# A decoder block on eight cores: one conditional load moved in the SP queue, projection order, lags and residual steps changed

**Profile.** How to read it: one execution, slowest core, us unless ns; L and a number is a source line. 1 busy time by engine, 2 the same in 40 slices (tenths; PEclk the granted TensorE clock), 3 DMA queues, 4 the chain that set the end, 5 groups by cost and what they waited for, 6 DMA issues and landing times.

```text
span 1050.8 us, 17140 instructions; the slowest of 8 cores (1044.1 to 1050.8 us)
## 1 busy us (share of the span) xinstructions
PE 949.8 (90%) x4992; PEld 475.7 (45%) x4992; DVE 578.1 (55%) x1066; ACT 458.1 (44%) x832; POOL 261.4 (25%) x303
## 2 busy tenths in 40 slices
PE   4568887898999998899999989888899999999996
PEld 1224454565666664344444444333344444444443
DVE  5217657565343433365457866755366766665566
ACT  0225474666777773144544634644000555555000
POOL 4265442351231214264512322212000000000000
PEclk9869899999999999899999999999899999999998
DMA  9954101053223218873256744379331654551221
GB/s 131 155 89 82 36 17 42 22 81 64 33 53 60 51 32 169 142 181 90 87 123 142 151 101 99 73 201 143 82 127 60 158 73 74 79 80 21 81 101 61
DMA packets 42460, 95.76 MB, mean 91 GB/s; under 512 B 6592, under 2 KB 15296, under 8 KB 41728
## 3 DMA queue, kind: packets, MB, share of 16 engines
q0 software_dynamic: 22432, 52.37, 32.1%
q1 hardware_dynamic: 19936, 42.29, 11.9%
HBM read 125.89 MB, written 16.78 MB: 136 GB/s over the span
## 4 chain that ended last, share of the span: by engine, by line
PE 70%; DMA 9%; DVE 7%; issue 6%; POOL 4%; ACT 2%; SPq 1%; DVEq 0%; ACTq 0%; POOLq 0%
PE ps L419 70%; DMA wout<-wout 2%; DMA wv<-wv 2%; POOL P L439 2%; DVE cbuf L452 1%; SPq L416 1%; DMA ropeS<-ropeS 1%; DVE hT L439 1%; DMA xT<-xT 1%; DMA k<-kst 1%; DMA wd<-wd 1%; ACT cbuf L436 1%; DVE row L452 1%; PE ps L423 1%; ACT abuf L436 0%
## 5 line engine op out<-in xcount | busy, mean ns | idle before, releaser
L419 PE MATMUL ps<-x1T,wgu 128*128 128x512 bf16 x1408 | 314.3, 382 | 9.9 <-DVE hT L439 7.0
L419 PEld LDWEIGHTS ps<-x1T,wgu 128*128 128x128 bf16 x1408 | 138.0, 98 | 179.9 <-issue 18.9
L452 DVE SCALAR_TENSOR_TENSOR cbuf<-abuf,small,cbuf 128x512 f32<-128x512 f32 x176 | 144.4, 821 | 119.9 <-ACT cbuf L436 109.1
L436 ACT ACTIVATE PT<-ps 128x512 bf16<-128x512 f32 (+1 forms) x288 | 153.5, 573 | 98.1 <-PE ps L419 94.7
L419 PE MATMUL ps<-wd,hT 128*128 128x512 bf16 x704 | 155.6, 383 | 6.6 <-DMA wd<-wd 6.6
L419 PE MATMUL ps<-PT,Vp 128*128 128x256 bf16 (+1 forms) x584 | 106.8, 266 | 12.1 <-DVE PT L817 12.1
L419 PEld LDWEIGHTS ps<-wd,hT 128*128 128x128 bf16 x704 | 69.3, 99 | 92.6 <-issue 11.5
L419 PE MATMUL ps<-q,k 72*128 72x256 bf16 x576 | 107.8, 268 | 0.0
L436 ACT ACTIVATE abuf<-ps 128x512 f32<-128x512 f32 x88 | 52.4, 595 | 119.2 <-PE ps L419 119.2
L410 POOL DMA_DIRECT2D wgu<-wgu x44 | 24.0, 545 | 315.7 <-PE ps L419 313.9
L439 POOL TENSOR_TENSOR mix<-m,m 128x512 bf16<-128x512 f32 x32 | 42.2, 1320 | 169.4 <-DVE m L452 166.6
(11 more groups left out here) (100 smaller groups left out, 1042.3 us busy)
## 6 DMA issues: line engine op xcount, KB each, us to landing
wgu<-wgu POOLq DMA_DIRECT2D x44, 512.0 KB, 6.2
xres<-x SPq DMA_DIRECT2D x16, 512.0 KB, 5.0
x1s<-row SPq DMA_DIRECT2D x16, 512.0 KB, 2.6
row<-x1s SPq DMA_DIRECT2D x16, 512.0 KB, 7.0
out<-row SPq DMA_DIRECT2D x32, 256.0 KB, 2.0
wd<-wd POOLq DMA_DIRECT2D x22, 256.0 KB, 7.7
wga<-wg POOLq DMA_DIRECT2D x16, 256.0 KB, 5.0
wgp<-wg POOLq DMA_DIRECT2D x16, 256.0 KB, 6.0
```

The lines of the kernel that those rows point to most:

```text
L419: S.op("pe", lambda e: e.matmul(out, lhsT, rhs, start=start, stop=stop), reads=[lhsT, rhs], writes=[out])
L436: S.op("act", lambda e: e.activation(out=out, in_=in_, func=func, **kw), reads=rd, writes=[out])
L452: S.op(eng, lambda e: e.scalar_tensor_tensor(out=out, in0=in0, scalar=scalar, in1=in1, op0=op0, op1=op1), reads=rd, writes=[out])
```

**Timings so far.**

| | before |
|---|---|
| time, median of 3 runs | 1053.4 us (1052.93 to 1054.4) |
| time of the profiled execution | 1052.57 us |
| its span (slowest core) | 1050.8 us |
| spans of the 8 cores | 1044.1 to 1050.8 us |
| TensorE matmuls busy | 949.8 us (90%) |
| VectorE / ScalarE / GpSimd busy | 578.1 / 458.1 / 261.4 us |
| granted TensorE clock, mean of that core | 0.966 |
| TensorE busy, 0 to 50, 50 to 100, 100 to 150 us | 50.00, 36.31, 43.45 us |
| granted clock in these stretches | 0.92, 0.81, 0.93 |
| DMA engines' busy share in these stretches | 0.95, 0.49, 0.11 |

**Reference program.**

```python
z = x @ w_in                                     # (2048, 4096): q, k, v | pool input u | gates
q, k = apply_rope(heads(q), cos, sin), apply_rope(heads(k), cos, sin)
gates = sigmoid(z[..., 2048:] + b_gate)          # g_attn, g_pool
# mixer A: each query sees its own block of 256 keys (causally) and the 3 past blocks
# whose mean key scores highest against it
y_attn = moba_attention(q, k, v) @ w_branch_attn
# mixer B: four groups of 128 channels, trailing mean over 2, 4, 8, 16 tokens minus the token,
# a 128x128 map each, and a scale per channel
y_pool = multiscale_pool(u, w_pool, pool_scale) @ w_branch_pool
mix = (g_attn * y_attn + g_pool * y_pool) @ w_out
x = layer_norm(ALPHA * x + mix, ln1_g, ln1_b)
# conv_ffn: (gelu(causal depthwise conv of x @ w_gate) * (x @ w_up)) @ w_down, width 2816
x = layer_norm(ALPHA * x + conv_ffn(x), ln2_g, ln2_b)
```

**Patch.** The load of AM (the mask of the block scores), which waited for wv, goes from the head of the SP queue to a place behind Q(1) of the first chunk, without that condition. In chunks 0 and 1 the order of tiles becomes K, U, Q, K, U, Q, U, U, V and the next rotary tables are loaded ahead of the last two U tiles. The sum over keys and its spreading are emitted at different tile ends, with a buffer for each group. Pooling products are emitted three tile ends after U, and not two. In attention the causal minimum trails by three items and the product by five, with six PT buffers. The output projection uses two fixed PSUM banks, takes the residual sum of each half as its bank is complete, spreads its later steps over more slots, and has other start values and prices in the weaving; the merge gets six banks.

```diff
-    ts("dve", hb[:], bgate, 0.5, None, ALU.mult)
-    ts("dve", ps0[:], pscale[:, 0:1], 0.5, None, ALU.mult)
-    ld(AM[:], am_d, [wv[:]])
...
         if kind == 0:
             defer(2, lambda: kmeans(c, g))
+            defer(4, lambda: kmeans_bd(c, g))
...
-            defer(2, (lambda c, g: lambda: pool_mm(c, g))(c, g))
+            defer(3, (lambda c, g: lambda: pool_mm(c, g))(c, g))
...
         c = 0
         yield from K(0)
+        ts("dve", hb[:], bgate, 0.5, None, ALU.mult)
+        ts("dve", ps0[:], pscale[:, 0:1], 0.5, None, ALU.mult)
         yield from U(0)
         yield from Q(0)
+        next(late)
+        yield from K(1)
         yield from U(1)
         next(late)
-        yield from K(1)
+        yield from Q(1)
+        rope_load(1)
+        ld(AM[:], am_d)
         yield from U(2)
         next(late)
-        yield from Q(1)
         yield from U(3)
-        next(late)
-        rope_load(1)
...
         c = 1
...
         yield from Q(0)
+        yield from K(1)
         yield from U(1)
-        yield from K(1)
+        yield from Q(1)
+        rope_load(2)
         yield from U(2)
-        yield from Q(1)
         yield from U(3)
-        rope_load(2)
...
-    LAG = 4
+    LAG = 5
...
-            if i >= 2:
-                causal(i - 2)
+            if i >= 3:
+                causal(i - 3)
...
     def o_mm(T_):
         half, tl = T_ // 8, T_ % 8
         for hv in range(2):
-            bk = obank()
+            bk = ps[hv]
...
-    def o_R(T_, bks):
+    def o_R(T_, hv):
...
+        hs = slice(hv * 512, (hv + 1) * 512)
+        stt("dve", rw[:, hs], xr[:, hs], 2.0 * ALPHA, ps[hv][:, :], ALU.mult, ALU.add)
+        S.op("dve", lambda e: e.bn_stats(out=st[:, hv * 6:hv * 6 + 6], in_=rw[:, hs]),
+             reads=[rw[:, hs]], writes=[st[:, hv * 6:hv * 6 + 6]])
...
-        stages = ((0, o_R), (2, o_S), (3, o_B), (5, o_C), (8, o_D), (10, o_tr))
+        stages = ((2, lambda T_: o_R(T_, 0)), (4, lambda T_: o_R(T_, 1)), (4, o_A), (5, o_S), (7, o_B), (9, o_C), (12, o_D), (14, o_tr))
+        for slot in range(4 * 8 + 11):
...
-    GEN[:] = ps[3:]
+    GEN[:] = ps[2:]
...
-    O0 = Stream(oproj(0, 1.7), 90.0)
+    O0 = Stream(oproj(0, 1.35), 120.0)
...
-    O1 = Stream(oproj(1, 3.0), 24.0)
+    O1 = Stream(oproj(1, 2.4), 24.0)
```

More of the change, by code:

```diff
@@ L325, in build_program @@
     kmbd = [T(f"kmbd{g}", [128, 2, 4, 8], BF16, o + g * 128) for g in range(2)]; o += 256
-    km = T("km", [128, 4], F32, o); o += 64
+    kms = [T(f"km{g}", [128, 4], F32, o + 32 * g) for g in range(2)]; o += 64
     uh = T("uh", [128, 4, 16], F32, o); o += 256
@@ L358, in build_program @@
     PT0 = 193 * KB + 512
-    PT = [T(f"PT{i}", [128, 512], BF16, PT0 + i * KB) for i in range(5)]
-    bT = T("bT", [128, 512], BF16, PT0 + 5 * KB)
+    PT = [T(f"PT{i}", [128, 512], BF16, PT0 + i * KB) for i in range(6)]
+    bT = T("bT", [128, 512], BF16, PT0 + 10 * KB)
     nt = T("nt", [128, 512], F32, PT0 + 6 * KB)
@@ L574, in kq_pair @@
             defer(2, lambda: kmeans(c, g))
+            defer(4, lambda: kmeans_bd(c, g))
     def kmeans(c, g):
+        km = kms[g]
         for i in range(4):
@@ L580, in kmeans, with kmeans_bd @@
                  reads=[src], writes=[junk[:], km[:, i:i + 1]])
+    def kmeans_bd(c, g):
+        km = kms[g]
         for hf in range(2):
@@ L783, in pv @@
             o = (b % 2) * 256
-            pt = PT[i % 5]
+            pt = PT[i % 6]
             last = i + 1 == len(items) or items[i + 1][2] != b
@@ L845, in attn @@
         n = len(items)
+        causal(n - 3)
         causal(n - 2)
@@ L900, in merge @@
             mg_load()
[L903 to L909, removed]
     def o_mm(T_):
         half, tl = T_ // 8, T_ % 8
-        bks = []
         for hv in range(2):
-            bk = obank()
+            bk = ps[hv]
             for j in range(8):
@@ L919, in o_mm, with o_A @@
                     yield 4
-            bks.append(bk)
-        return bks
     def ld_xres(T_):
         ld(xres[T_ % 3][:], x_d[T_ * 128:(T_ + 1) * 128, :])
-    def o_R(T_, bks):
+    def o_R(T_, hv):
         s = T_ % 4
         rw, xr = row[s], xres[T_ % 3]
-        st, mv = stt_[:, s, :], mv_[:, s, :]
[L930 to L934, removed]
+        st = stt_[:, s, :]
+        hs = slice(hv * 512, (hv + 1) * 512)
+        stt("dve", rw[:, hs], xr[:, hs], 2.0 * ALPHA, ps[hv][:, :], ALU.mult, ALU.add)
+        S.op("dve", lambda e: e.bn_stats(out=st[:, hv * 6:hv * 6 + 6], in_=rw[:, hs]),
+             reads=[rw[:, hs]], writes=[st[:, hv * 6:hv * 6 + 6]])
+    def o_A(T_):
+        s = T_ % 4
+        st, mv = stt_[:, s, :], mv_[:, s, :]
         S.op("dve", lambda e: e.bn_aggr(out=mv[:, 0:2], in_=st), reads=[st], writes=[mv[:, 0:2]])
@@ L961, in o_tr @@
         tl = T_ % 8
-        pT = obank()[:, :].bitcast(BF16)
+        pT = nbank()[:, :].bitcast(BF16)
         for dt in range(8):
@@ L972, in oproj @@
         ld_xres(t0 + 1)
-        stages = ((0, o_R), (2, o_S), (3, o_B), (5, o_C), (8, o_D), (10, o_tr))
-        todo = {}
-        slot = 0
-        def run_slot():
+        stages = ((2, lambda T_: o_R(T_, 0)), (4, lambda T_: o_R(T_, 1)), (4, o_A), (5, o_S), (7, o_B), (9, o_C), (12, o_D), (14, o_tr))
+        for slot in range(4 * 8 + 11):
             n = 0.0
[L979 to L1001, removed]
-            for d, fn in stages:
[L1003 to L1007, removed]
+            for d, fn in stages:
+                tl, r = divmod(slot - d, 4)
+                if r == 0 and 0 <= tl < 8:
+                    fn(t0 + tl)
+                    if fn is o_tr:
+                        n += 2.0
+            if slot % 4 == 0 and slot < 32:
+                T_ = t0 + slot // 4
+                if T_ + 2 < t0 + 8:
+                    ld_xres(T_ + 2)
+                g = o_mm(T_)
+            if slot < 32:
+                n += next(g)
+                if slot % 4 == 3:
+                    next(g, None)
+            else:
+                n += 4.0
+            yield n * f
     nload = [0]
```

**Predicted.** The order of the queues, not TensorE, was taken to hold the first 512 tokens. Terms of 21 + 5 + 2 + 5 + 4 = 37 us, less 4 us, gave 1020 us, between 1006 and 1034.

**Effect.** Faster: a run takes 4.8% less time than it did.

The kernel after took 1003.72 us (median of 4 runs), against 1053.42 us before on the same chip: a ratio of 0.9524, 95% interval 0.9505 to 0.9542, that is 50 us less. A ratio is turned into us by the median of the kernel before beside it: 1053.42 us here, 1052.89 us for halves_only and am_plus_oproj, 1051.29 us for the other experiments. The profiled execution's slowest core has a span of 1001.1 us, where it was 1050.8 us.

The account below looks back on a forecast made before the run.

Parts of the forecast that it names:

- the queue: First 512 tokens: letting the kst copies go early starts the second chunk at 55 us, not 76.71; 21 us gained.
- the projection's term: Output projection: wout in place through a later start, 5 us; residual halves taken as banks fill, 4 of 7.3 us.
- the term of the two longer lags: TensorE's waits for pooling and attention: longer lags take 5 of 11.0 us and 2 of 12.1 us.
- The first step: First 512 tokens: AM's load waits for wv until 43.12 us, holding the kst copies, so GpSimd waits 15.15, TensorE 16.02 us.
- The longer attention lag: Attention: distance from causal minimum to its product stays at two items, so only 2 of 12.1 us of waits go.
- The longer pooling lag: Pooling: the longer lag should take 5 of the 11.0 us that TensorE waits.
- The deduction of 4 us: Whole kernel: 4 us taken off the sum because earlier starts meet token and weight loads sharing the DMA engines.
- The strongest counter-argument: Start returns only 3 us; fixed banks and output projection price cost 10 us net; 1060 us, chance of slower 0.04.

Follow-up runs that it names:

- halves_only: Kernel before with the output projection's new code (fixed banks, residual halves, later slots, six merge banks) but old start value and prices; 1042.55 us, ratio 0.9898.
- am_plus_oproj: Kernel before with the load of AM moved and the whole output projection's part, old tile order, tables and lags; 1007.08 us, ratio 0.9561.

**Why the prediction was right in direction and wrong in size.**

The main cause of the outcome: of the 50 us (1053.42 to 1003.72), 31.1 us come from the output projection's part of the change, shown by a kernel with that part alone, at 1020.01 us (ratio 0.9704). 12.9 us come from the moved load of AM, shown by a kernel with that alone (0.9877). Both together gave 0.9561, 46.2 us. The prediction had it the other way round: 21 us for the queue and 9 us for the output projection. That its total of 33 us fell only 17 us short is in part luck: the projection's term was 22 us too small, while the queue's term was 8 us and the term of the two longer lags some 3 us too large.

- The first step, that the load of AM held the copies of kst and with them TensorE, was right. With the load moved and nothing else, the second token chunk started at 59.77 us where it had started at 76.71. The size was off: 21 us were forecast at that point and 16.9 measured, since TensorE still waited 6.8 us for a pooled tile before the last value tiles; and 12.9 us reached the end.
- The tile order and the earlier rotary tables added nothing to that start: it lies at 60.21 us in the kernel after.
- The longer attention lag was given 2 us because the distance from the causal minimum to its product does not change. TensorE's wait for PT went from 12.1 to 10.1 us, as forecast. But it was 8.5 us in a kernel that differs from the kernel after in one price only, so a difference of 2 us proves little, and what the lag is worth in time was not measured alone.
- The longer pooling lag was given 5 us. With tile order, tables and lags left as before, and both other parts in, the kernel took 1007.08 us, so all of these together are worth some 3.9 us (0.9561 against 0.9524), where the two lags alone were given 7. The pooling waits fell by 11.3 us, but about 9 us came back as waits for the rotation's products, the key sums, the U copy and wqk. The forecast counted a wait removed as time gained. Which of these edits moved which wait was not separated.
- The step that failed is the sum's term for the output projection, 5 us for wout and 4 us for row, 9 us where 31.1 were measured. It had only those two waits. The waits for wd, 6.6 us in the list of TensorE's waits in the kernel before, were left out, though the second output projection decides them: its end allows the last eleven loads of wd, and its price in the weaving was lowered from 3.0 to 2.4, which lets it end earlier. Before, five of these loads were issued at 729.81 us, behind the first product that uses wd at 728.6 us. With only that price put back into the kernel after, five were again issued behind it, TensorE waited 7.1 us for wd, and the kernel took 1014.33 us, a ratio of 0.9656 where the kernel after has 0.9524. With the output projection's part alone, the stretch from the first product with wd to the end became 9.9 us shorter, for which nothing had been forecast.
- The two waits that the term did have were counted at their own length, and less. In the stretch of the wd waits the granted clock was 0.81, and 6.6 us of waiting cost about 10 us. Of the row waits 6.8 us lie between 600 and 650 us, where the granted clock was 0.93. With the output projection's part alone, the first feed-forward half, in which they lie, became 10.3 us shorter (4 us were given for row), and the merge, in which the wait for wout lies, 8.2 us (5 us were given).
- The deduction of 4 us for loads meeting on the DMA engines is hardly seen in the waits: TensorE waited 14.9 us for xT, wu and wqk before, 13.3 us with the load of AM moved alone and 16.8 us in the kernel after. Why only 12.9 of the 16.9 us reached the end with that load moved stays open.
- The strongest counter-argument, that fixed banks and prices might cost 10 us, named a real interaction. The new start value and prices with the old residual code were worth only 5.8 us (ratio 0.9945): the waits for wd went, but those for row grew from 7.3 to 15.7 us and the merge's stage became 8.1 us longer. The new code of the output projection (fixed banks, residual in halves, later slots, a sixth bank for the merge) with the old start value and prices was worth 10.7 us. Together they were worth 31.1 us.

What stays open: which piece of the new code of the output projection takes the row waits away, and how the last 4 us divide among order, tables and lags.

**What to carry to other kernels.**

When a change moves the end of one of two interleaved streams, list every load that is only emitted after that end, and look at when the other stream first needs it; a few microseconds of late weights are in the list of waits already. Count a scattered wait with the low clock around it, from windows over the stretch, not by the wait alone. A denser interleaving and the code that lets it run without bank waits are to be tried together: here they were worth 5.8 and 10.7 us singly, and 31.1 us together.

**What was not expected of the hardware.**

Five or six waits for wd within about 9 us brought the granted clock of a 27 us stretch to 0.81 in the kernel before, and to 0.81 again when the price was put back, where it is 1.00 without them; in the kernel before, with 6.6 us of waiting, the stretch held 80 weight loads and not 125. The clock fell during the longest of these waits (3.43 us), and stayed at 0.50 from 737 to 743 us, while the waits that followed were only 0.65 to 0.67 us. Single waits of 2.56 and 2.51 us for row were also followed by a granted clock of 0.50 (622 to 625 us) and 0.57 (642 to 646 us).

In the kernel with only the load of AM moved, the cores of one execution ranged from 1024.3 us at a mean clock of 0.983 to 1035.9 us at 0.973, though all do the same work; the kernel before ranged from 1044.1 to 1050.8 us. The mean of the eight spans fell by 17.5 us between these two executions and the slowest span by 14.9 us, so a part of the gain did not reach the slowest core, which sets the time. Why the cores differ was not looked into.
